# Neighbourhood attention with its mask inside the bias table, and modulation sums in another order

### Which function is being tuned?

```python
sh1, sc1, g1, sh2, sc2, g2 = split(silu(c) @ w_mod + b_mod, 6)      # modulation, 6 x 1024
q = rms_norm_2(split_heads(h @ w_q), q_gain)                        # 16 heads of 64
k = rms_norm_2(split_heads(h @ w_k), k_gain)
s_loc = q . k_window * Dh ** -0.5 + rpb[:, dr, dc]                  # window of 8 rows x 16 columns
s_ctx = q . k_ctx * Dh ** -0.5                                      # 256 context tokens
p = softmax([s_loc, s_ctx])
x = x + g1 * (p_loc @ v_window + p_ctx @ v_ctx) @ w_o
x = x + g2 * conv_ffn(rms_norm_2(x) * (1 + sc2) + sh2)
```

### Which lines change?

The host writes the mask into the bias table (-1e30 outside of the window), so the window constants and the 16 subtractions of GpSimd go. The query gain is positive, and the instruction of the score minimum has `scale=-1.0` instead of `1.0`. `na_max` waits once for the table's transfer. The 21 modulation sums are dealt anew.

```diff
-C_WIN = 5 * P
-C_LEFT, C_RIGHT = C_WIN + T1, C_WIN + T1 + T2
+C_LEFT, C_RIGHT = 5 * P, 5 * P + T2
...
-OWN_STEPS = {("na_k", 0): (0, 0, 1), ("na_k", 1): (0, 0, 2), ("na_k", 2): (1, 0, 1), ("na_q", 0): (2, 1, 0), ("na_k", 3): (0, 0, 1),
-             ("na_q", 1): (2, 0, 3), ("na_q", 2): (0, 0, 3), ("na_q", 3): (0, 1, 0)}
-OWN_LAST = 3
+OWN_STEPS = {("na_k", 0): (0, 0, 1), ("na_k", 1): (0, 0, 5), ("na_k", 2): (1, 0, 1), ("na_q", 0): (0, 0, 0), ("na_k", 3): (0, 0, 3),
+             ("na_q", 1): (4, 0, 0), ("na_q", 2): (0, 0, 3), ("na_q", 3): (0, 0, 1)}
+OWN_LAST = 2
...
             pool.memset(tab[:, NA_HEADS, :], 0.0).then_inc(tab_done, 1)
-            pool.wait_ge(tab_in, 16)
-            for h in range(NA_HEADS):
-
-                pool.tensor_tensor(tab[:, h, :], cst[0:T2, C_WIN:C_WIN + T1], tab[:, h, :], ALU.subtract).then_inc(tab_done, 1)
             pool.wait_ge(xr_done, KT)
...
-            v_.tensor_scalar(qgain, vcol(V_QG), -NA_DIM ** -0.5, None, ALU.mult).then_inc(mod_vec, 1)
+            v_.tensor_scalar(qgain, vcol(V_QG), NA_DIM ** -0.5, None, ALU.mult).then_inc(mod_vec, 1)
...
-                dve.wait_ge(tab_done, h + 2)
+                if h == 0:
+                    dve.wait_ge(tab_done, 1)
+                    dve.wait_ge(tab_in, 16)
...
-                v_.tensor_tensor_reduce(out=o, in0=o, in1=tab[:, h:NA_HEADS + 1:NA_HEADS - h, :], scale=1.0, scalar=3.0e38,
+                v_.tensor_tensor_reduce(out=o, in0=o, in1=tab[:, h:NA_HEADS + 1:NA_HEADS - h, :], scale=-1.0, scalar=3.0e38,
                                         op0=ALU.add, op1=ALU.min, accum_out=na_nmax[0:T2, b:b + 1]).then_inc(ns_max, 1)
...
-    c[0:T2, C_WIN:C_WIN + T1] = np.where(seen, 0.0, 1.0e30)
...
-    return np.ascontiguousarray(rpb[:, dr, dc].transpose(1, 0, 2).reshape(T2, -1))
+    start = np.clip(q % GRID_W - WIN_W // 2, 0, GRID_W - WIN_W)
+    key = k % GRID_W
+    seen = (key[None, :] >= start[:, None]) & (key[None, :] < start[:, None] + WIN_W)
+    return np.ascontiguousarray(np.where(seen, rpb[:, dr, dc], -1.0e30).transpose(1, 0, 2).reshape(T2, -1).astype(np.float32))
```

More of the change, by code:

```diff
@@ L2242, in constants @@
     c[:, C_RIGHT:C_RIGHT + T2] = q < SEQ - 1
-    start = np.clip(q % GRID_W - WIN_W // 2, 0, GRID_W - WIN_W)
-    key = own.ravel() % GRID_W
-    seen = (key[None, :] >= start[:, None]) & (key[None, :] < start[:, None] + WIN_W)
-    c[0:T2, C_WIN:C_WIN + T1] = np.where(seen, 0.0, 1.0e30)
     c[:, C_EPS], c[:, C_EPS2], c[:, C_ONE] = EPS, EPS * EPS, 1.0
```

### What does the profiler show before the change?

How to read it: one execution, slowest core, us unless ns; L and a number is a source line. 1 busy time by engine, 2 the same in 40 slices (tenths; PEclk the granted TensorE clock), 3 DMA queues, 4 the chain that set the end, 5 groups by cost and what they waited for, 6 DMA issues and landing times.

```text
span 768.9 us, 14128 instructions; the slowest of 8 cores (762.0 to 768.9 us)
## 1 busy us (share of the span) xinstructions
PE 755.1 (98%) x5902; PEld 689.5 (90%) x5902; DVE 499.0 (65%) x794; ACT 366.9 (48%) x588; POOL 120.2 (16%) x110
## 2 busy tenths in 40 slices
PE   7999999999999999999999999999998999999997
PEld 5899999999999999999999999999997998793344
DVE  4654966657867755767887777887745465634553
ACT  5656356468554544445454544554421333723330
POOL 0000000002011000113545541122631110000000
PEclk9999999999999999999999999999999999999999
DMA  8934246434448753467876677767268769999970
GB/s 241 316 112 165 110 151 193 151 115 160 165 172 256 264 185 137 173 203 235 267 257 235 204 246 261 252 246 260 56 203 263 246 220 328 347 337 337 345 277 15
DMA packets 27999, 167.35 MB, mean 218 GB/s; under 512 B 3248, under 2 KB 3776, under 8 KB 11728
## 3 DMA queue, kind: packets, MB, share of 16 engines
q1 hardware_dynamic: 19872, 135.93, 51.9%
q0 software_dynamic: 3744, 15.05, 6.4%
q10 hardware_dynamic: 4320, 15.47, 5.8%
HBM read 166.18 MB, written 0.26 MB: 216 GB/s over the span
## 4 chain that ended last, share of the span: by engine, by line
PE 88%; DMA 5%; POOL 3%; DVE 1%; issue 1%; ACT 1%; SPq 0%; DVEq 0%; POOLq 0%; ACTq 0%
PE ps L1628 22%; PE ps L1629 22%; PE ps L1630 22%; PE ps L2136 5%; PE ps L1678 3%; DMA own_w<-w_mod 3%; PE ps L2177 3%; POOL tab L589 2%; DMA tab<-rpb 2%; DMA w_raw<-w 1%; PE ps L2144 1%; PE ps L2072 1%; PE ps L1905 1%; PE ps L1927 1%; PE ps L2050 1%
## 5 line engine op out<-in xcount | busy, mean ns | idle before, releaser
L1082 DVE TENSOR_TENSOR w_lo<-w_raw,w_hi 128x2048 fp32r<-128x2048 f32 (+3 forms) x90 | 197.9, 2198 | 103.4 <-ACT w_hi L612 96.3
L612 ACT ACTIVATE w_hi<-w_raw 128x2048 fp32r<-128x2048 f32 (+1 forms) x84 | 158.5, 1887 | 64.3 <-PE ps L1630 42.5
L1629 PE MATMUL ps<-xf_lo,w_hi 128*128 128x256 f32 x352 | 99.5, 283 | 0.0
L1630 PE MATMUL ps<-xf_hi,w_lo 128*128 128x256 f32 x352 | 99.4, 283 | 0.0
L1628 PE MATMUL ps<-xf_hi,w_hi 128*128 128x256 f32 x352 | 99.0, 281 | 0.4 <-DVE ft L1380 0.4
L1628 PE MATMUL ps<-xg_hi,w_hi 128*128 128x256 f32 (+1 forms) x256 | 72.9, 285 | 0.0
L1630 PE MATMUL ps<-xg_hi,w_lo 128*128 128x256 f32 (+1 forms) x256 | 72.3, 283 | 0.0
L1629 PE MATMUL ps<-xg_lo,w_hi 128*128 128x256 f32 (+1 forms) x256 | 72.2, 282 | 0.0
L1628 PEld LDWEIGHTS ps<-xf_hi,w_hi 128*128 128x128 f32 x352 | 66.9, 190 | 0.6 <-issue 0.6
L1630 PEld LDWEIGHTS ps<-xf_hi,w_lo 128*128 128x128 f32 x352 | 66.0, 188 | 0.0
L1629 PEld LDWEIGHTS ps<-xf_lo,w_hi 128*128 128x128 f32 x352 | 65.9, 187 | 0.0
(11 more groups left out here) (362 smaller groups left out, 2040.1 us busy)
## 6 DMA issues: line engine op xcount, KB each, us to landing
w_raw<-w SPq DMA_DIRECT2D x122, 1024.0 KB, 7.0
wm<-w_mod ACTq DMA_DIRECT2D x27, 512.0 KB, 5.5
own_w<-w_mod POOLq DMA_DIRECT2D x21, 512.0 KB, 6.6
w_raw<-w SPq DMA_DIRECT2D x4, 768.0 KB, 6.2
tab<-rpb POOLq DMA_DIRECT2D x1, 1280.0 KB, 12.1
cst<-cst SPq DMA_DIRECT2D x1, 1092.0 KB, 16.9
x<-x SPq DMA_DIRECT2D x1, 1088.0 KB, 22.2
xall<-xall SPq DMA_DIRECT2D x2, 512.0 KB, 12.8
```

Source lines behind the costliest of these rows:

```text
L612: act.activation(whi[j % SPLIT_SLOTS][:, 0:cols], raw[SLOT[n]][:, 0:cols], ACT.Copy).then_inc(w_hi, 1)
L1082: return v_.tensor_tensor(to, full, high.bitcast(F32), ALU.subtract)
L1629: mm(o, w_h, x_l, start=False, stop=False, **kw)
L1630: return mm(o, w_l, x_h, start=False, stop=last, **kw)
```

### What were the times without the change?

| what | value |
|---|---|
| timed, median of 3 (lowest to highest) | 817.96 us (789.64 to 865.38) |
| profiled execution, its own time | 770.84 us |
| its span, slowest core (all cores 762.0 to 768.9) | 768.9 us |
| granted TensorE clock, core 5 (slowest) and core 1 | 0.995 and 1.000 |
| PE busy | 755.1 us (98%) |
| DVE busy | 499.0 us (65%) |
| POOL busy | 120.2 us (16%) |
| chain of waits, share of PE | 88% |
| chain, own_w transfers, POOL tab L589, tab transfer | 3%, 2%, 2% |
| own_w transfers, median from issue to landing | 6.6 us (21 of 512 KB) |
| w_raw transfers, median from issue to landing | 7.0 us (122 of 1024 KB) |

### What happened to the run time?

Change in run time: +0.3%.

The change makes the kernel 0.3% slower: the ratio of its times to those of the kernel before is 1.003, with a 95% interval of 1.0019 to 1.0041. The medians of all ten runs are 781.88 us (772.79 to 796.71) against 787.76 (770.27 to 865.38); both hold runs in which the cores of a die ran at a lower clock, and the ratio goes by the others alone, 772.8 to 774.3 us against 770.3 to 771.8. The loss is clear of the noise, and small. In the profiled executions the slowest core spans 770.9 us, before 768.9.

The account below looks back on a forecast made before the run. The prediction took TensorE, busy 98% of the span, as the bound: -5.4 us of wait and clock + 3.4 us coming back = -2.0 us of 768.9 (0.3%). It gave a timed median of 812 us, between 767 and 838.

Parts of the forecast that it names:

- The gain: TensorE's wait for the `k_raw` copy between 544 and 634 us, plus lowered clock behind it: at most 5.4 us off.
- the wait of 3.7 for the copy out of PSUM: TensorE's one wait from 544 to 634 us, for VectorE's copy of `k_raw`: 3.7 us, to be removed.
- 1.7 of lowered clock: Two stretches behind the `k_raw` wait at granted clocks of 0.90 and 0.81: 1.7 us, to be removed.
- the term for what comes back: New wait at `na_q` 1, four sums before its scale and split: 2.4 us plus perhaps 1 of clock, 3.4 us.
- the landing: Fourth block for the `na_q` 1 sums: starts about 595.5 us, takes the page's 6.6, lands near 602; split ends 606.9.
- TensorE's own time: TensorE, 3.7 us earlier than before, wants the `na_q` 1 split at about 604.5 us: a wait of 2.4 us.
- the clock: Lowered clock behind the new wait for the `na_q` 1 split: perhaps 1 us.
- The place of the wait: TensorE waits at the `na_q` 1 split, which ends at 606.9 us but is wanted at about 604.5: 2.4 us.
- a ring of three: Block buffers for `na_q` 1: three transfers start at about 587 us, the fourth waits for the first sum, about 595.5.
- Its way to slower: Fourth block takes about 12 us, wait grows to 8 us, profiled run near 774 us; slower by over 2%: chance 0.09.
- the table work of GpSimd: 16 subtractions, 15 us, before the block transfers; without them transfers can start at about 545 instead of 560 us.
- The timed median: Predicted at 812 us, between 767 and 838; timed runs known then spread from 789.64 to 865.38 us.

### Why was the prediction wrong?

The forecast was a small gain, 2.0 us of a profiled span of 768.9, and a timed median of 812 us between 767 and 838. Measured was a small loss, a ratio of 1.003 (1.0019 to 1.0041), with 770.9 us for the slowest core and a timed median of 781.88 us.

- The main cause of the outcome: four modulation sums stand in front of the split of the weights for the attention's second value unit, and three of their four blocks take 10.2 to 13.1 us to land (slowest core). The last is there only at 603.1 us, the split ends at 607.9, and TensorE waits for it on every core, 1.3 to 4.5 us; on seven of the eight it then runs at a granted clock of 0.50 for a while. With these four sums put behind the split, and nothing else changed, the slowest core fell from 770.9 to 764.7 us and the ratio to the kernel before to 0.993 (0.9907 to 0.9952); with one in front and three behind it was 0.9925 (0.9902 to 0.9947).
- The gain was sized as 5.4 us, the wait of 3.7 for the copy out of PSUM and 1.7 of lowered clock, and that was right for the core that set the time: its stretch from the first key copy to the first score matmul was 90.3 us, and 85.0 without a wait. The other cores had less to win, 1.7 us in the median (86.7 against 85.0).
- The step that failed is the term for what comes back, put at 3.4 us (a wait of 2.4 and 1 of clock). On the slowest core it was 7.1 us: 4.3 of wait and 2.8 of clock. In the median of the cores it was 6.0 (91.0 against 85.0). So the net was +1.8 us from the slowest core's stretch before to the slowest core's stretch after (90.3 to 92.1) instead of -2.0, close to the 2.0 us by which the span grew.
- Three errors make up the 3.7 us that were missing. First, the landing. The forecast had the fourth block asked for at about 595.5 us and, with the median of 6.6, landed near 602. On the slowest core it was asked for at 592.94, took 10.2 and landed at 603.1, so the split ended 1.0 us later than forecast. That it was no more is luck, as one error hid most of the other. The median over the whole run was the wrong figure: in the kernel before, the two blocks asked for at 591.79 and 593.17 us, in this very place, took 10.4 and 10.3 us:

```profile
own_w<-w_mod POOLq DMA_DIRECT2D x1, 512.0 KB, 10.4
own_w<-w_mod POOLq DMA_DIRECT2D x1, 512.0 KB, 10.3
```

- Second, TensorE's own time. The forecast took 5.4 us off, but moved TensorE forward by only 3.7, to 604.5. In the kernel before it came to this unit at 608.64; less 5.4 that is 603.2, and in the run it was ready at 603.6. That is 0.9 us more of waiting.
- Third, the clock. It was known from the kernel before to fall behind a wait, where 3.7 us of wait had cost 1.7 us more, but 1 us was put in for it. On the slowest core it cost 2.8 behind a wait of 4.3; on another core 1.7 behind a wait of 4.5. The Trainium skill, TensorE: Matmul & The Clock Gate, "Part 1: The HAM clock gate", says that the clock is set by how busy the array has been recently, at 1.2 or 2.4 GHz. The trace agrees: in this stretch the granted clock of the slowest core falls to 0.50 (1.2 GHz) only in the last microsecond of the wait, and it is 1.00 in the same stretch of the run with the sums behind the split.
- The place of the wait was right (the split of that unit), and so was its cause, a block in a ring of three that is asked for only after the first sum. What the forecast did not see is that the second and third block come late too: the second sum waited 7.28 us, the third 0.86. Its way to slower named a landing of 12 us, but for the fourth block alone.
- The Trainium skill, DMA: Bandwidth & Descriptors, "Issuing engines are not separate DMA queues", says that transfers started from different engines run on the same 16 DMA engines and interleave. This trace agrees: with the block transfers of GpSimd and two weight transfers of SyncE asked for within 2.6 us, the DMA share is 1.02 and the second block of 512 KB takes 12.2 us.
- That the table work of GpSimd stood in front of the block transfers, and that taking it off helps, was right. With the new table and the old deal two runs took 767.19 and 767.73 us, beside 771.5 to 772.43 for the kernel before. The new deal alone, with the old table, has a ratio of 1.0139 (1.0116 to 1.0162).
- The timed median was 30 us too high since it leant on the first three runs of before (789.64 to 865.38 us), all of them at least 17 us above that kernel's fastest ones (770.3 to 771.8). The range held the measured one, by its width.

### What carries over to other kernels?

Before side work that waits for a transfer is put in front of an operation that feeds the critical engine, ask for the landing time of each transfer it needs, read from transfers that start in the same place and not from the median of the run: one sum in front cost nothing, four cost 1%. When an earlier wait is taken away, move the critical engine forward by the wait and by the clock lost behind it, or the next wait comes out too short. Look at the waits of all cores: the slowest core after the change (core 1) was one that had not waited in this stretch before it.

### What did the runs show of the hardware?

A single wait of TensorE in a long busy stretch cost 1.4 to 1.9 times its length where the clock fell behind it: waits of 2.5 to 4.5 us came with 1.7 to 2.8 us of lost clock, and not more for the longer ones; behind a wait of 1.3 us the clock stayed at 1.00. A transfer of 512 KB took from 3.6 to 13.1 us on one core within 90 us (shortest, median and longest):

```profile
DMA to landing us min/median/max: 3.6/6.4/13.1
```

The six longest of the 21, 9.5 to 13.1 us, were asked for within 6.2 us behind a pair of weight transfers, or 0.2 us ahead of one; the other fifteen took at most 7.4.
